# Adding expert outputs to the residual in DRAM instead of to a zeroed buffer, in an encoder block on 8 cores

## The chip, the cores and the metric

The kernel runs on the 8 cores of one Trainium2 chip. Each core takes 2 of the 16 sequences (4096 tokens of 1024 channels) and runs the same program on them; the cores exchange nothing. The metric is the device time in microseconds of the slowest core. Every core has engines of its own: PE (matrix products), DVE (vector), ACT (activations), POOL (GpSimd) and SP (here only an issuer of DMAs), and 16 DMA engines that all its transfers share.

## The reference, cut to what matters

```python
x = x + merged @ w_out                     # stage C; the residual x1
h = rms_norm(x, norm2_g)
x = x + expert_choice_ffn(h, ...)          # stage E
g = sigmoid(rms_norm(x, norm3_g) @ w_ple_gate + b_ple_gate)
e = rms_norm(p @ w_ple, ple_norm_g)
out = rms_norm(x + g * e, final_g)         # stage F

def expert_choice_ffn(h, w_router, w_gate, w_up, w_down):
    aff = softmax(h @ w_router)                        # 16 experts
    top_val, top_idx = top_k(aff.T, 256)               # every expert takes 256 tokens of a sequence
    ...
    ye = (silu(xg @ w_gate) * (xg @ w_up)) @ w_down * top_val
    return zeros((s, d)).at[top_idx].add(ye)           # a token may be taken by several experts, or by none
```

## The kernel before

The work of a core is a row of stages with a barrier (`P.barrier()`) after each. At a barrier every engine waits for the semaphores of all that was issued before it, DMAs included; only the semaphores whose names begin with "cv" (the weight conversion) are left out. The two sequences pass stages A, B and C one after the other, then stages E and F run once over both.

**Stage A** loads x in tiles of 128 tokens, normalises and transposes it, and multiplies by the first 1536 columns of w_in. **Stage B** first loads the other 2048 columns of w_in into the tile `WA` (`load_w`, line 761, eight DMAs on POOL's queue, which turn f32 into bf16), and then runs the depthwise convolution as matrix products (`convB`, L592) and its layer norm. Nothing in stage B reads `WA`; stage C does. **Stage C** computes the gates, w_out and the residual, and for each tile stores x1 to the DRAM tensor `X1` (`x_scr` in the profile) and its norm h2 to `H2` (`h_scr`), 512 KB and 256 KB, both by SP; two tiles `x1t` are used in turn, so that a tile waits for the store two tiles earlier. **Weight conversion** runs beside all this: `convert_weights(2, ...)` (L465) stands once in each of the 24 blocks of 512 tokens of stages A, B and C and issues from POOL four DRAM-to-DRAM DMAs of 1 MB (f32 to bf16, expert weights to `W16`). POOL issues its DMAs in order; the queue of POOL is "software_dynamic" in the profile, that of SP "hardware_dynamic".

**The buffer.** In stage B of the second sequence `zero_acc()` (line 763, L368) issues from SP eight DMAs of 2 MB from a DRAM tensor of zeros to the DRAM tensor `ACC` (`acc_scr`). They carry the semaphore `accz`, for which the barrier after stage B waits.

**Stage E** picks the tokens (top-k on DVE, L838 to L841, more than 200 us in which PE has nothing to do), then for each of 16 experts gathers rows of `H2` (L877), runs the three products (L903, L928) and scatters four tiles of 128 rows (`scatterE`, L942): an indirect DMA on POOL whose `compute_op` adds the rows of `ye` to the rows of `ACC` that `idxT` names. Scatters of one sequence wait for each other.

**Stage F** runs over 32 tiles of 128 tokens. `f_load(i)` loads x1 into `x2[slot]` by SP (L1001), then lets POOL add the rows of `ACC` to that tile with an accumulating DMA (L1002), which waits for the first; a third DMA loads the tile of p (`ptf`, L1004). There are 6 slots; the loads run 5 tiles ahead. `f_stage1` takes the sum of squares on ACT (L437, `h<-x`), POOL makes the reciprocal root of it in two small instructions (L440, L442; `rms_rstd` with `pool_pow`), ACT scales (L1009) and casts p (L1011, `pbf`). `f_stage2` transposes and multiplies on PE; ACT evicts (L1028, L1029). `f_stage3` has two more roots by way of ACT (L437, `x<-e` and `ot<-x`) and POOL, five DVE instructions (L1056 twice, L1064, L1066, L1068), and the store of the tile (`out<-ot`, SP, L1070).

**What sets the order.** Every call of `P.op` names what it reads and writes. A planner (`_schedule_seg`) simulates each stage with estimated costs (`CostProbe`) and writes one fixed order for each engine: of the next 48 operations of an engine, the one that can start first, at a tie the one that was named first; DMAs of one issuer keep their order. Its estimate of a DMA of n bytes is 2.0 + n/150e3 us until it has landed, so 5.5 us for 512 KB, with 1.0 us of POOL or 0.1 us of SP to issue it. On the chip each engine works through its order and waits where an operand is not there yet; what stands behind a waiting instruction waits with it. The rows of stage F show SP's order: each store of a tile is followed by the loads that refill the slot.

Of the kernel before, what the change touches and what calls it, by code (L numbers as in the profile page):

```python
# [6 lines left out]
F32 = mybir.dt.float32  # L7
# [4 lines left out]
ALU = mybir.AluOpType  # L12
# [3 lines left out]
D = 1024  # L16
NSEQ = 2
TOK = NSEQ * S
# [267 lines left out]
def build(debug=False, stop_after=None):  # L286
# [3 lines left out]
    def dram(name, shape, dt, kind):  # L290
        return nc.dram_tensor(name, list(shape), dt, kind=kind).ap()
# [14 lines left out]
    gains = dram("gains", [5, D], F32, "ExternalInput")  # L306
    colpack_d = dram("colpack", [128, 168], F32, "ExternalInput")
    ident_d = dram("ident", [128, 128], F32, "ExternalInput")
    zeros_d = dram("zeros", [512, D], F32, "ExternalInput")
    out = dram("out", [TOK, D], F32, "ExternalOutput")  # L310
    X1 = dram("x1_scr", [TOK, D], F32, "Internal")
    H2 = dram("h2_scr", [TOK, D], BF16, "Internal")
    ACC = dram("acc_scr", [TOK, D], F32, "Internal")
    W16 = [dram("w16_%d" % m, [NE, D, D], BF16, "Internal") for m in range(3)]

    ARENA = 206 * K
# [13 lines left out]
    P = Prog(nc, stack)  # L330
# [10 lines left out]
    idxT = pers.take("idxT", [128, 2, 32], I32)  # L341
# [6 lines left out]
    def dump(name, ap, reads, eng='sp'):  # L348
        if not debug:
            return  # L350
        t = dram("dbg_" + name, list(ap.shape), ap.dtype, "ExternalOutput")
        dbg_outs.append("dbg_" + name)
        P.op('sp', lambda e: e.dma_start(out=t, in_=ap), reads=reads, dma='dbg_' + name)
# [5 lines left out]
         writes=['wr'], dma='su_wr')  # L359
# [2 lines left out]
    P.op('dve', lambda e: e.memset(ones_row[:], 1.0), writes=['ones_row'])  # L362
    P.op('dve', lambda e: e.memset(epsT[:], EPS), writes=['eps'])
    P.op('dve', lambda e: e.memset(mhalf[:], -0.5), writes=['mhalf'])

    def zero_acc():
        for j in range(TOK // 512):
            P.op('sp', lambda e, j=j: e.dma_start(out=ACC[j * 512:(j + 1) * 512, :], in_=zeros_d), writes=[('ACC', j)], dma='accz')  # L368

    gb = Bump(nc, base, 8 * K, 20 * K)  # L370
    g1b = gb.take("g1b", [128, D], F32)
# [48 lines left out]
    def load_w(dst, src, key, nk, eng='pool'):  # L420
        def emit(e):
            return [e.dma_start(out=dst[:, k, :], in_=src[k * 128:(k + 1) * 128, :]) for k in range(nk)]
        P.op(eng, emit, writes=[key], dma='w_' + key if isinstance(key, str) else 'w_' + "_".join(map(str, key)), ndma=nk)
# [3 lines left out]
         writes=['Wpool'], dma='w_Wpool', ndma=4)  # L427
# [147 lines left out]
    def zpadA(i):  # L575
        P.op('dve', lambda e: e.memset(vpad[:, i, 0:15], 0.0), writes=[('vz', i, 0)])
        P.op('dve', lambda e: e.memset(vpad[:, i, 15 + S:VW], 0.0), writes=[('vz', i, 1)])
        P.op('dve', lambda e: e.memset(upad[:, i, 0:8], 0.0), writes=[('uz', i, 0)])
        P.op('dve', lambda e: e.memset(upad[:, i, 8 + S:UW], 0.0), writes=[('uz', i, 1)])
# [98 lines left out]
    def loadC(s, i):  # L678
        xs = i % 4
        rows = slice(s * S + i * 128, s * S + (i + 1) * 128)  # L680
        P.op('sp', lambda e: e.dma_start(out=XTC[xs][:], in_=x[rows, :]), writes=[('xtC', xs)], dma='xtC%d' % xs)
# [53 lines left out]
    for s in range(NSEQ):  # L735
        load_w(WA[:, :, 0:1536], w_in[:, 0:1536], 'WA', 8)
        for i in range(4):
            zpadA(i)
        for b in range(4):
            for tl in range(4):  # L740
                tileA(s, b, tl)
            for jp in range(4):
                transA(s, b, jp)
            for i in range(4):
                pairA(b, i)
            for i in range(4):
                uA(b, i)
            convert_weights(2, ('u', b, 3))
            if b >= 1:
                pool_block(b - 1)  # L750
        pool_block(3)
        if s == 0:
            dump("hT", hT[:], [('hT', b, jp) for b in range(4) for jp in range(4)])
            dump("vpad", vpad[:], [('v', b, i) for b in range(4) for i in range(4)])
            dump("upad", upad[:], [('u', b, i) for b in range(4) for i in range(4)])
            dump("dd", dd[:], [('d', b, i) for b in range(4) for i in range(4)])
        P.barrier()
        if stop_after == 'A':
            stopped = True
            break  # L760
        load_w(WA, w_in[:, 1536:3584], 'WA', 8)
        if s == 1:
            zero_acc()
        for b in range(4):
            for i in range(4):
                convB(b, i)
            convert_weights(2, ('cb', 3))
            lnB(b)
        if s == 0:
            dump("c_act", c_act[:], [('ca', b, i) for b in range(4) for i in range(4)])  # L770
        P.barrier()
        if stop_after == 'B':
            stopped = True
            break
        for i in range(3):
            loadC(s, i)
        for b in range(4):
            for j in range(8):
                gateC(b, j)
            convert_weights(2, ('mg', b % 2, 7))  # L780
            if s == 0 and b == 0:
                dump("mg", mgs[0][:], [('mg', 0, j) for j in range(8)])
            for tl in range(4):
                tileC(s, b, tl)
        P.barrier()
        if stop_after == 'C':
            stopped = True
            break
# [60 lines left out]
    def trix(bk, src):  # L849
        def emit(e):  # L850
# [9 lines left out]
         reads=['idxf'], writes=['idxf'])  # L860
    P.op('dve', lambda e: e.tensor_copy(out=idxT[:], in_=idxf[:]), reads=['idxf'], writes=['idxT'])  # L861
    P.op('act', lambda e: e.activation(out=tvT[:], in_=psf(bv)[:, 0:64].rearrange("p (h c) -> p h c", h=2), func=AF.Copy),
         reads=[('ps', bv)], writes=['tvT'])
# [75 lines left out]
    def scatterE(e_, q):  # L939
        s_, hh = q // 2, q % 2  # L940
        ys = q % 2
        P.op('pool', lambda e: e.indirect_dma_start(  # L942
            out=ACC, out_offset=bass.IndirectOffsetOnAxis(ap=idxT[:, hh, s_ * 16 + e_: s_ * 16 + e_ + 1], axis=0),
            in_=ye[ys][:], in_offset=None, compute_op=ALU.add),
            reads=[('ye', ys, 0), ('ye', ys, 1), 'idxT'], writes=[('ACCs', s_)], dma='sc%d' % ys)

# [29 lines left out]
    x2 = [fb.take("x2_%d" % i, [128, D], F32) for i in range(NS3)]  # L976
# [21 lines left out]
    def f_load(i):  # L998
        slot = i % NS3
        rows = slice(i * 128, (i + 1) * 128)  # L1000
        P.op('sp', lambda e: e.dma_start(out=x2[slot][:], in_=X1[rows, :]), writes=[('x2', slot)], dma='fx1_%d' % slot)  # L1001
        P.op('pool', lambda e: e.dma_start(out=x2[slot][:], in_=ACC[rows, :], accum_op=ALU.add), reads=[('x2', slot)], writes=[('x2', slot)],  # L1002
             dma='fac_%d' % slot)
        P.op('sp', lambda e: e.dma_start(out=ptf[slot][:], in_=p_in[rows, :]), writes=[('ptf', slot)], dma='fpt_%d' % slot)  # L1004

    def f_stage1(i):
# [108 lines left out]
def make_in_maps(inputs, ncores=8):  # L1115
    g = lambda k: np.asarray(inputs[k], dtype=np.float32)
    x = g("x")
    p = g("p")[0]
    conv_w = g("conv_w")[0]
    colpack = np.zeros((128, 168), np.float32)  # L1120
    colpack[:, 0:16] = g("b_gate")[0].reshape(16, 128).T
    colpack[:, 16:140] = conv_w.T.reshape(4, 128, 31).transpose(1, 0, 2).reshape(128, 124)
    colpack[:, 140:144] = g("conv_b")[0].reshape(4, 128).T
    colpack[:, 144:148] = g("conv_ln_g")[0].reshape(4, 128).T
    colpack[:, 148:152] = g("conv_ln_b")[0].reshape(4, 128).T
    colpack[:, 152:160] = g("pool_scale")[0].reshape(8, 128).T
    colpack[:, 160:168] = g("norm3_g")[0].reshape(8, 128).T
    gains = np.stack([g("norm1_g")[0], g("norm2_g")[0], g("norm3_g")[0], g("ple_norm_g")[0], g("final_g")], axis=0)
    shared = {
        "w_in": np.ascontiguousarray(g("w_in")[0]),  # L1130
        "w_conv_out": np.ascontiguousarray(g("w_conv_out")[0]),
        "w_pool": np.ascontiguousarray(g("w_pool")[0]),
        "w_out": np.ascontiguousarray(g("w_out")[0]),
        "w_router": np.ascontiguousarray(g("w_router")[0]),
        "w_exp_gate": np.ascontiguousarray(g("w_exp_gate")[0]),
        "w_exp_up": np.ascontiguousarray(g("w_exp_up")[0]),
        "w_exp_down": np.ascontiguousarray(g("w_exp_down")[0]),
        "w_ple_gate": np.ascontiguousarray(g("w_ple_gate")[0]),
        "w_ple": np.ascontiguousarray(g("w_ple")[0]),
        "b_ple_gate": np.ascontiguousarray(g("b_ple_gate")[0].reshape(1, D)),  # L1140
        "gains": np.ascontiguousarray(gains),
        "colpack": colpack,
        "ident": np.eye(128, dtype=np.float32),
        "zeros": np.zeros((512, D), np.float32),
    }
    maps = []
    for c in range(ncores):
        m = dict(shared)
        m["x"] = np.ascontiguousarray(x[2 * c:2 * c + 2].reshape(TOK, D))
        m["p"] = np.ascontiguousarray(p[2 * c:2 * c + 2].reshape(TOK, 256))  # L1150
        maps.append(m)
    return maps
# [13 lines left out]
```

How the kernel before makes its waits and increments, by code:

```python
                    def run(eh, waits=waits, o=o, sem=sem):  # L245
                        for s_, v_ in waits:
                            eh.wait_ge(sems[s_], v_)
                        r = o.emit(eh)
                        if isinstance(r, (list, tuple)):
                            assert o.dma is not None and len(r) == o.ndma
                            for x in r:
                                x.then_inc(sem, 16)
                        else:
                            assert o.dma is None or o.ndma == 1
                            r.then_inc(sem, 16 if o.dma is not None else 1)
# [8 lines left out]
                def runb(eh, waits=waits):  # L264
                    for s_, v_ in waits:
                        eh.wait_ge(sems[s_], v_)
```

## Time and profile before

| | |
|---|---|
| time, median of 3 runs | 2812.83 us (2805.97 to 2909.51) |
| profiled execution: span of the slowest core (core 6) | 2813.1 us |
| spans of the 8 cores in it | 2762.8 to 2813.1 us |
| PE / DVE / ACT / POOL busy (core 6) | 66% / 43% / 28% / 14% of the span |
| chain that ended last (core 6) | PE 48%, DVE 18%, DMA 17%, no known waiting 7%, unknown queue 4%, ACT 3% |
| moved by DMA (core 6) | 406.59 MB; software_dynamic 52.8% and hardware_dynamic 25.6% of 16 engines' span |

The span runs from the first to the last instruction of a core. The profiled execution's 2813.1 us and the median of the runs are the same within 0.01%, so a sum in the trace's microseconds can be read as a time. The shares are means over stages with different limits; a change to one stage has to be read from that stage.

### The profile page before, as it was taken

How to read it: one execution, taken by the hardware profiler on the slowest of the kernel's cores; microseconds unless marked ns; L12 is line 12 of the kernel's file. 1: busy time of each engine (PE TensorE's matmuls, PEld its weight loads, DVE VectorE, ACT ScalarE, POOL GpSimd, SP SyncE). 2: the span in 40 equal slices, each digit the busy share in tenths (PEclk: the TensorE clock that was granted, in tenths of full speed). 3: DMA queues.
4: the chain of work that ended last, by engine and by line, in shares of the span. 5: the costliest groups of instructions: out<-in, count | busy, mean ns of one | idle time of the engine just before them, and what ended most of it. 6: DMA issues, size and time to landing. Idle time of an engine off the chain costs nothing.

```text
span 2813.1 us, 28142 instructions; the slowest of 8 cores (2762.8 to 2813.1 us)
## 1 busy us (share of the span) xinstructions
PE 1867.2 (66%) x8992; PEld 854.7 (30%) x9160; DVE 1216.4 (43%) x1748; ACT 783.0 (28%) x1257; POOL 400.8 (14%) x513
## 2 busy tenths in 40 slices
PE   0869976676486953567810007989899999928775
PEld 0324333232232421233310004444444444413232
DVE  2467643343357741334349991212121212216665
ACT  2411233343430220233410001211111212127775
POOL 2010000000100100000000001221222121223453
PEclk7979988898798986888955558999999999969887
DMA  9699999976699999999983004686868787566874
GB/s 201 95 107 120 114 124 151 150 132 115 153 121 144 158 113 134 136 137 144 144 157 122 0 0 126 164 232 162 226 176 215 188 206 198 83 153 175 207 185 112
DMA packets 217298, 406.59 MB, mean 145 GB/s; under 512 B 16192, under 2 KB 119360, under 8 KB 216896
## 3 DMA queue, kind: packets, MB, share of 16 engines
q0 software_dynamic: 128352, 188.57, 52.8%
q1 hardware_dynamic: 88800, 216.20, 25.6%
q8 instruction: 76, 1.25, 0.2%
q14 instruction: 70, 0.57, 0.1%
HBM read 450.65 MB, written 192.94 MB: 229 GB/s over the span
## 4 chain that ended last, share of the span: by engine, by line
PE 48%; DVE 18%; DMA 17%; issue 7%; another core or an unknown queue 4%; ACT 3%; POOL 1%; SPq 1%; DVEq 0%; ACTq 0%; POOLq 0%
PE ps L903 15%; PE ps L506 11%; PE ps L928 7%; PE ps L592 5%; DMA x_scr<-x1t 5%; DMA h_scr<-h2t 5%; DMA xtA<-x 3%; DVE ti L839 3%; DVE affT L841 3%; DVE tv L838 3%; PE ps L605 2%; PE ps L642 2%; DMA x<-x_scr 2%; PE ps L671 1%
## 5 line engine op out<-in xcount | busy, mean ns | idle before, releaser
L506 PE MATMUL ps<-hT,WA 128*128 128x512 bf16 x1758 | 413.6, 390 | 77.3 <-DMA WA<-w_in 32.9
L903 PE MATMUL ps<-xgT,we 128*128 128x512 bf16 x2000 | 445.4, 381 | 22.7 <-DVE xgT L897 9.5
L903 PEld LDWEIGHTS ps<-xgT,we 128*128 128x128 bf16 x2048 | 198.9, 98 | 264.1 <-issue 35.4
L592 PE MATMUL ps<-vpad,dg 128*128 128x512 bf16 x970 | 229.8, 397 | 64.4 <-DVE dg L583 63.0
L506 PEld LDWEIGHTS ps<-hT,WA 128*128 128x128 bf16 x1792 | 176.7, 100 | 294.7 <-issue 101.6
L915 DVE TENSOR_TENSOR hidT<-ps,sge 128x512 bf16<-128x512 f32 x128 | 88.5, 691 | 361.0 <-PE ps L903 332.4
L928 PE MATMUL ps<-we,hidT 128*128 128x512 bf16 x1008 | 222.7, 379 | 20.8 <-DVE hidT L915 20.0
L942 POOL DMA_INDIRECT acc_scr<-ye,idxT x64 | 100.9, 1577 | 599.6 <-DVE ye L936 299.8
L914 ACT ACTIVATE sge<-ps 128x512 f32<-128x512 f32 x128 | 76.4, 597 | 344.6 <-PE ps L903 255.5
L1018 PE MATMUL ps<-Wpg,h3T 128*128 128x512 bf16 x496 | 137.5, 423 | 32.9 <-DVE h3T L1049 26.7
L592 PEld LDWEIGHTS ps<-vpad,dg 128*128 128x128 bf16 x992 | 99.5, 101 | 196.5 <-issue 90.7
L853 PE MATMUL ps<-ident_f,tv 32*128 32x32 f32 x4 | 1.0, 394 | 232.1 <-DVE ti L839 232.1
L671 PE MATMUL ps<-Wout,mg 128*128 128x512 bf16 x498 | 131.3, 419 | 22.4 <-DVE mg L660 21.5
L928 PEld LDWEIGHTS ps<-we,hidT 128*128 128x128 bf16 x1024 | 99.1, 98 | 144.5 <-issue 27.4
L583 DVE TENSOR_TENSOR dg<-ident_bf,colpack_s 128x3968 bf16<-128x3968 bf16 x32 | 136.9, 4283 | 11.5 <-PE ps L592 7.0
L642 PE MATMUL ps<-c_act,Wco 128*128 128x512 bf16 x248 | 72.8, 417 | 90.8 <-DMA WA<-w_in 73.7
L465 POOL DMA_DIRECT2D w<-w_exp_gate x32 | 24.1, 759 | 627.8 <-DVE upad L528 159.5
L877 POOL DMA_INDIRECT xg<-h_scr,idxT x64 | 62.2, 971 | 317.0 <-DVE idxT L861 297.9
L706 PE MATMUL ps<-ident_bf,h2t 128*128 128x128 bf16 x256 | 25.4, 259 | 123.0 <-DVE st L436 46.3
L897 DVE COPY xgT<-ps 128x1024 bf16<-128x1024 bf16 x32 | 22.1, 691 | 179.4 <-PE ps L889 179.4
L437 ACT ACTIVATE h2t<-x1t 128x1024 bf16<-128x1024 f32 x32 | 33.8, 1056 | 206.5 <-DMA h_scr<-h2t 102.6
L895 ACT ACTIVATE xgT<-ps 128x1024 bf16<-128x1024 bf16 x32 | 32.6, 1023 | 199.3 <-PE ps L889 199.3
(142 smaller groups left out, 2452.8 us busy)
## 6 DMA issues: line engine op xcount, KB each, us to landing
we<-w SPq DMA_DIRECT2D x384, 256.0 KB, 6.9
w<-w_exp_gate POOLq DMA_DIRECT2D x32, 1024.0 KB, 67.7
w<-w_exp_up POOLq DMA_DIRECT2D x32, 1024.0 KB, 74.6
w<-w_exp_down POOLq DMA_DIRECT2D x32, 1024.0 KB, 78.8
xtA<-x SPq DMA_DIRECT2D x40, 512.0 KB, 11.3
x_scr<-x1t SPq DMA_DIRECT2D x32, 512.0 KB, 19.9
x<-x_scr SPq DMA_DIRECT2D x32, 512.0 KB, 6.0
x<-acc_scr POOLq DMA_DIRECT2D x32, 512.0 KB, 7.7
```

The source lines that it names most:

```text
L506: r = e.matmul(psf(bk), lhsT=W[:, k, c0:c0 + 128], rhs=hT[:, k, b * 512:(b + 1) * 512], start=(k == 0), stop=(k == 7))
L583: P.op('dve', lambda e: e.tensor_tensor(out=dg[sl][:], in0=ident_bf[:].unsqueeze(1).broadcast_to([128, 31, 128]), in1=colpack[:, C_CW + i ...
L592: r = e.matmul(psf(bk), lhsT=dg[sl][:, k, :], rhs=vpad[:, i, b * 512 + k: b * 512 + k + 512], start=(k == 0), stop=(k == 30))
L642: r = e.matmul(psf(byc), lhsT=Wco[:, i, j * 128:(j + 1) * 128], rhs=c_act[:, i, blk], start=(i == 0), stop=(i == 3))
L671: r = e.matmul(psf(bo), lhsT=mg[:, k, tl * 128:(tl + 1) * 128], rhs=Wout[:, k, h * 512:(h + 1) * 512], start=(k == 0), stop=(k == 7))
L838: P.op('dve', lambda e: e.max(out=tv[:, c8], in_=affT[:]), reads=['affTw'] + [('affT', i4) for i4 in range(4)], writes=[('tv', r_)])
L839: P.op('dve', lambda e: e.max_index(out=ti[:, c8], in_max=tv[:, c8], in_values=affT[:]), reads=[('tv', r_), 'affTw'], writes=[('ti', r_)])
L903: r = e.matmul(psf(bk), lhsT=W[:, k, f * 128:(f + 1) * 128], rhs=xgT[:, k, :], start=(k == 0), stop=(k == 7))
L915: P.op('dve', lambda e: e.tensor_tensor(out=hidT[:, f, :], in0=psf(bu), in1=sge[s2][:], op=ALU.mult), reads=[('ps', bu), ('sge', s2)], wri ...
L928: r = e.matmul(psf(bk), lhsT=hidT[:, f, q * 128:(q + 1) * 128], rhs=Wd[:, f, h * 512:(h + 1) * 512], start=(f == 0), stop=(f == 7))
L942: P.op('pool', lambda e: e.indirect_dma_start(out=ACC, out_offset=bass.IndirectOffsetOnAxis(ap=idxT[:, hh, s_ * 16 + e_: s_ * 16 + e_ + 1] ...
L1018: e.matmul(psf(bg_), lhsT=h3T[s2][:, k * 128:(k + 1) * 128], rhs=Wpg[:, k, h * 512:(h + 1) * 512], start=(k == 0), stop=False)
```

## The change

The rows of an expert are added to `X1` itself. With that the tensor of zeros, `ACC`, its zeroing in stage B of the second sequence and the accumulating load in stage F are gone; stage F's load of x1 brings the finished sum. The scatters keep their number, size, indices and queue. Nothing else is edited; the planner makes its orders anew from the shorter list.

```diff
-    zeros_d = dram("zeros", [512, D], F32, "ExternalInput")
...
-    ACC = dram("acc_scr", [TOK, D], F32, "Internal")
...
-    def zero_acc():
-        for j in range(TOK // 512):
-            P.op('sp', lambda e, j=j: e.dma_start(out=ACC[j * 512:(j + 1) * 512, :], in_=zeros_d), writes=[('ACC', j)], dma='accz')
...
         load_w(WA, w_in[:, 1536:3584], 'WA', 8)
-        if s == 1:
-            zero_acc()
...
         P.op('pool', lambda e: e.indirect_dma_start(
-            out=ACC, out_offset=bass.IndirectOffsetOnAxis(ap=idxT[:, hh, s_ * 16 + e_: s_ * 16 + e_ + 1], axis=0),
+            out=X1, out_offset=bass.IndirectOffsetOnAxis(ap=idxT[:, hh, s_ * 16 + e_: s_ * 16 + e_ + 1], axis=0),
             in_=ye[ys][:], in_offset=None, compute_op=ALU.add),
...
         P.op('sp', lambda e: e.dma_start(out=x2[slot][:], in_=X1[rows, :]), writes=[('x2', slot)], dma='fx1_%d' % slot)
-        P.op('pool', lambda e: e.dma_start(out=x2[slot][:], in_=ACC[rows, :], accum_op=ALU.add), reads=[('x2', slot)], writes=[('x2', slot)],
-             dma='fac_%d' % slot)
         P.op('sp', lambda e: e.dma_start(out=ptf[slot][:], in_=p_in[rows, :]), writes=[('ptf', slot)], dma='fpt_%d' % slot)
```

## Rows read from the trace of the kernel before

**Rows 1.** The cores: span and mean granted TensorE clock.
```profile
core 6: 2813.1 us, clock 0.847
core 7: 2806.8 us, clock 0.856
```

**Rows 2.** Chain that ended last, core 6, 1020 to 1110 us: start, length, what.
```profile
1027.33 73.50 another core or an unknown queue
```

**Rows 3.** Waits, 820 to 1130 us: core 6, then core 7 (total, times, longest).
```profile
DVE st L436 <- DMA WA<-w_in: 59.4, 1, 59.4
...
DVE st L436 <- DMA WA<-w_in: 33.5, 1, 33.5
```

**Rows 4.** Timeline of POOL, core 6, at stage B's start: first and second sequence.
```profile
201.98 0.75 POOL L465 DMA_DIRECT2D w<-w_exp_up  x1 [18.06 <-issue]
...
947.86 0.75 POOL L465 DMA_DIRECT2D w<-w_exp_up  x1 [91.72 <-issue]
948.75 4.25 POOL L422 DMA_DIRECT2D WA<-w_in  x8
```

**Rows 5.** DMA queues, core 6, 872 to 950 us: packets, MB, share of 16 engines.
```profile
q1 hardware_dynamic: 259, 11.80, 83.0%
q0 software_dynamic: 987, 0.99, 18.6%
```

**Rows 6.** Timeline of SP's DMA issues, core 7: the first of each stage.
```profile
379.60 6.22 SPq L681 DMA_DIRECT2D xtC<-x  x3
715.64 85.93 SPq L477 DMA_DIRECT2D xtA<-x  x16
...
1086.67 6.36 SPq L681 DMA_DIRECT2D xtC<-x  x3
1441.71 926.43 SPq L814 DMA_DIRECT2D we<-w  x384
2480.02 0.33 SPq L987 DMA_DIRECT2D pgb<-gains  x1
```

**Rows 7.** Windows, core 6: engines busy (instructions), granted clock, DMA share, GB/s.
```profile
540.00:707.00 167.00, 114.41 (x600) 52.63 (x609) 62.99 (x135) 64.22 (x102) 5.95 (x8) 0.86 0.74 130
...
1280.00:1450.00 170.00, 110.40 (x571) 51.28 (x579) 60.75 (x127) 59.22 (x94) 5.94 (x8) 0.83 1.03 146
```

**Rows 8.** The scatters' line L942, core 6: issue to landing.
```profile
DMA to landing us min/median/max: 6.2/9.5/12.1
```

**Rows 9.** Groups, core 6, stage F: the accumulating load; its waits stand last.
```profile
L1002 POOL DMA_DIRECT2D x<-acc_scr x32 | 28.4, 887 | 80.3 <-DMA x<-x_scr 64.1 <-ACT pbf L1011 4.7 <-ACT ot L437 3.5
```

**Rows 10.** Chain that ended last, core 6, 2600 to 2626 us.
```profile
2604.53 1.29 DVE ot L1068
...
2606.40 5.25 DMA x<-x_scr
...
2613.75 1.30 DVE ot L1068
```

**Rows 11.** DMA queues, core 6, 2487 to 2515 us, where stage F fills its slots.
```profile
q0 software_dynamic: 644, 2.38, 42.6%
```

**Rows 12.** Timeline of SP's stores, core 7, stage F: the first and the last six.
```profile
2530.68 0.34 SPq L1070 DMA_DIRECT2D out<-ot  x1
...
2752.42 45.43 SPq L1070 DMA_DIRECT2D out<-ot  x6
```

**Rows 13.** Windows of stage F (PE, PEld, DVE, ACT, POOL): core 7, then core 6.
```profile
2480.00:2806.80 326.80, 215.32 (x1024) 86.99 (x1024) 191.59 (x328) 213.48 (x385) 134.50 (x224) 0.84 0.65 171
...
2515.00:2550.00 35.00, 29.42 (x151) 12.63 (x155) 20.96 (x43) 32.11 (x55) 14.46 (x27) 0.88 0.40 103
2550.00:2760.00 210.00, 157.06 (x735) 63.36 (x748) 138.20 (x231) 153.88 (x280) 99.56 (x168) 0.87 0.78 193
```

**Rows 14.** Timeline of ACT, core 6, end of stage F: two tiles after the last load.
```profile
2783.68 1.06 ACT L437 ACTIVATE ot<-x 128x1024 f32<-128x1024 f32 x1 [0.21 <-DVE x L1066]
...
2792.14 1.06 ACT L437 ACTIVATE ot<-x 128x1024 f32<-128x1024 f32 x1 [1.85 <-DVE x L1066]
```

More of the change, by code:

```diff
@@ L1143, in make_in_maps @@
         "ident": np.eye(128, dtype=np.float32),
-        "zeros": np.zeros((512, D), np.float32),
     }
```

## The prediction

> **What bounds the kernel now.** I read the cores first, because the time is that of the slowest: core 6 ends at 2813.1 us, core 7 at 2806.8, at nearly the same clock [rows 1]. A gain on one core counts only until another is last, so I sum on both. Then the chain of waits: in the stretch where the second sequence passes from stage B to stage C it has one piece of 73.50 us that no engine explains [rows 2]. The waits name it: DVE's first instruction of stage C stands 59.4 us behind the load of WA on core 6, and 33.5 us on core 7 [rows 3]. (The rest of the 73.50 us is stage B's own tail on DVE and ACT, during which PE has nothing to do.) POOL's timeline shows why that load is late: between the two halves of one conversion, where the program has no wait, POOL stood 91.72 us, and only then issued WA's eight DMAs; at the same place in the first sequence it stood 18.06 us [rows 4]. The queues show what ran meanwhile: SP's queue, which holds the zeroing, took 83.0% of the 16 DMA engines and POOL's 18.6% [rows 5]. So POOL could not hand over descriptors while the zeros were written.
>
> Stage E (1038.3 us on core 7, the issue of L814 to that of L987 [rows 6]) holds the top-k and the experts' products, and the change leaves both alone. Stage F (326.8 us on core 7) has no engine that is full: ACT, the busiest but for PE's overlapping work, has 213.48 us of work in it [rows 13]. There POOL waits 64.1 us for x1 tiles before it may issue the accumulating load [rows 9], and the chain goes through that wait: DVE finishes a tile, SP stores it and loads into the slot, the load takes 5.25 us, POOL issues behind it, and only then comes the root for which DVE's next tile stands, 9.22 us after the one before (2613.75 - 2604.53) [rows 10]. The root is two tiny instructions, but POOL works in order and the accumulating load stands ahead of them.
>
> **The change, part by part.**
>
> *The zeroing goes (stage B, second sequence).* SP loses eight DMAs; it has nothing else there. POOL's stall should shrink from 91.72 to about the 18.06 us of the first sequence [rows 4], so WA is issued some 74 us earlier, more than the 59.4 or 33.5 us by which it is late. The wait goes to zero, and the end of stage B's own work is late next. Bounds: 0 if the stall is the conversions' own, the whole wait if not; I take the whole, as the first sequence has the same conversions and no such wait. Core 6: -59.4; core 7: -33.5 [rows 3].
>
> *Stage C, second sequence.* On core 7 it takes 1441.71 - 1086.67 = 355.0 us, in the first sequence 715.64 - 379.60 = 336.0 us [rows 6]. The DMA engines had drained in the second half of the first one (share 0.74), but not of the second (1.03) [rows 7], where conversions that the zeros held up were still to be moved. The stores of x1 and h2, for which the tiles wait, share the engines with them. Without the zeros I expect the first sequence's length: -19.0 us on core 7. Bounds: 0 to -19.0; I take -19.0, because the row with the drained engines is the same stage with the same loads. This brings core 7 to 2806.8 - 33.5 - 19.0 = 2754.3. Core 6 has at least its 59.4, thus at most 2753.7, so core 7 is the one to follow.
>
> *The scatters go to X1.* 64 DMAs as before, same rows, same queue; a median of 9.5 us, 6.2 to 12.1 [rows 8]. X1 has the shape of ACC. I take 0. Bounds: where a scatter is waited for, it can cost or gain what the spread allows, about 3 us each way; four tiles in succession at the end of stage E make that 12 us either way. No wait is added: the barrier after stage C covers the stores of x1.
>
> *Stage F loses 32 accumulating loads.* POOL loses 28.4 us of issuing and the 64.1 us of waiting [rows 9]; the DMA engines lose 16 MB.
> First the filling of the slots, 28 us (2487 to 2515) in which POOL's queue took 42.6% of the engines [rows 11]: at most 28 x 0.426 = 12 us go, at least 0 if the six loads on SP's queue set it alone. I take 10.
> Then the pace. On core 7 the stores go from 2530.68 to 2752.42 + 45.43 = 2797.85 us [rows 12], 31 steps of 8.62 us. The floor is ACT's work, 213.48/32 = 6.67 us a tile [rows 13]. How near the planned order can come to it shows where the loads were not yet waited for: from 2515 to 2550 us ACT was busy 32.11 of 35 us (92%), from 2550 to 2760 only 153.88 of 210 (73%) [rows 13]. So 6.67/0.92 = 7.27, say 7.3 us. The other bound is the pace of the last tiles, after all loads are in: 8.46 us from ot to ot (2792.14 - 2783.68) [rows 14]. I take 7.3 for the 26 steps up to the tail, as the stretch of 35 us has all stages of the pipeline running and the tail has not: 26 x (8.62 - 7.30) = 34 us. The tail keeps its length. Stage F: -44 us, bounds 0 + 4 (26 x 0.16) and 12 + 26 x 1.95 = 63. What is late next is ACT itself, and the tiles of p, for which ACT waits at their old places.
>
> **The sum** on core 7: 2806.8 - 33.5 - 19.0 - 0 - 44 = 2710.3. On core 6 it is at most 2813.1 - 59.4 - 44 = 2709.7. I predict **2710 us**, 3.7% less. The profiled 2813.1 us and the median 2812.83 us are one time for this purpose.
>
> **The rivals.**
> (1) *Stage F is not set by the loads.* Its planned order is a ping-pong of ACT, POOL and DVE, which goes no faster than the tail does: 4 us from the pace, 10 from the filling or nothing. For it: the tail's 8.46 us is almost the present 8.62 [rows 12, 14]. Against: ACT's 92% before the loads matter. Time: 2754.3 - 14 = 2740, or 2754 with nothing.
> By the Trainium skill (DMA: Bandwidth & Descriptors, "Issuing engines are not separate DMA queues") all issuers' DMAs run on the same 16 engines, and issuing from several engines only saves the time to issue. By that alone, taking the load from POOL gives back issue time of an engine with slack, which is rival 1's end, 2754; the rows of POOL's wait go against it, since here the issue is held in order before other work.
> (2) *Stage C keeps its excess*, because it stems from the faster second stage A and not from the zeros: 2806.8 - 33.5 - 44 = 2729. For it: I have no row that separates the two. Against: the drained engines of rows 7. With rival 1 as well: 2759.
> (3) *The change does not free WA.* POOL's queue is full of conversions by itself, and its stall stays: stage B and C give nothing, 2813.1 - 44 = 2769 on core 6. Against: 18.06 us in the first sequence [rows 4].
> (4) *Slower: ACT stands before the loads.* The planner now believes a tile is there 5.5 us after its load, where it counted both transfers before. It may place the sum of squares (ACT, L437) of a far tile that early, in front of work for the tile at hand; ACT then waits for a load that was only issued after the store of the tile before, and the turn is serial: 8.46 (tail) + 0.6 (store to load) + 5.25 (load) + 1.1 (the square itself) = 15.4 us a tile [rows 10, 14]. Against 7.3 that is 8.1 us for each tile so placed; all 26 make 2710 + 211 = 2921. From 12 or 13 tiles on (103/8.1) the whole gain is gone, and from 20 it is over 2% slower. Against: the planner believes ACT is the fullest engine, and at a tie takes older work first.
>
> **How the numbers follow.** Forecast 0.58; rival 1 0.18; rival 2 0.12, both together 0.06; rival 3 0.04; rival 4 0.02. About 2% can be told from no change here, so 2757 us is the border. Forecast, rival 1 and rival 2 lie below it: 0.88. Both together and rival 3 lie within 2%: 0.10. Slower 0.02. The range goes down to 2675 (stage F's 63 us instead of 44, the scatters' 12 and a few us of core spread) and up to 2760, which takes in rival 1 and 2 alone and together.
>
> **What would show it.** Right: the wait for WA at the second B/C border is gone on all cores and POOL's stall there is below 40 us; stage C's two lengths are within 5 us; in stage F no DMA of POOL, store to store 7.3 us, ACT above 85% busy up to the tail. Wrong: a wait for WA that is still there (rival 3); second stage C some 19 us longer than the first (rival 2); store to store above 8.2 us with POOL and DVE waiting for each other (rival 1); ACT waiting for x1 tiles with some 5 us each, many times (rival 4); scatters that land later than 12 us (the sum's zero).

## The result, and the profile after

| | before | after |
|---|---|---|
| times of the runs that are compared | 2805.97, 2812.83 us | 2714.04, 2729.25 us |
| ratio of these, with its 95% interval | | 0.9684 (0.9613 to 0.9756) |
| profiled span of the slowest core | 2813.1 us (core 6) | 2727.7 us (core 3) |

The change makes the kernel faster by 3.2%, about 89 us; the forecast was 2710 us, 3.7%. The median over all four runs after, 2763.47 us, is no measure of the change: in two of them the cores of one die showed a lower granted clock than the other, and these are left out here and in every ratio below.

The cores that answer to [rows 1] (span, granted clock):

```profile
core 3: 2727.7 us, clock 0.859
...
core 7: 2713.3 us, clock 0.869
```

All of them are shorter, and another core is now the last. Where the time went is read from three lengths, each from SP's first DMA of a stage, as in [rows 6]. On core 7:

```profile
703.94 80.70 SPq L471 DMA_DIRECT2D xtA<-x  x16
1036.18 7.59 SPq L675 DMA_DIRECT2D xtC<-x  x3
1377.77 920.92 SPq L806 DMA_DIRECT2D we<-w  x384
2408.58 0.33 SPq L979 DMA_DIRECT2D pgb<-gains  x1
```

From the second sequence's stage A to stage E it is 673.8 us (1377.77 - 703.94), where it was 726.1 (1441.71 - 715.64). Stage F is 304.7 us (to the core's end at 2713.3), where it was 326.8. The same three lengths, as means over the 8 cores of each profiled execution, with two more of stage F (its start to the first store; the mean step between the first 27 stores):

| us | second A, B, C | stage E | stage F | to first store | step |
|---|---|---|---|---|---|
| before | 725.5 | 1035.7 | 324.0 | 49.9 | 8.48 |
| after | 660.0 | 1037.9 | 304.4 | 39.5 | 8.28 |

**Stages B and C.** POOL's timeline on core 6 answers to [rows 4]: the stall between the two halves of one conversion is back to the first sequence's length, and WA's load follows it.

```profile
882.49 0.75 POOL L459 DMA_DIRECT2D w<-w_exp_up  x1 [19.38 <-issue]
883.38 4.25 POOL L416 DMA_DIRECT2D WA<-w_in  x8
```

19.38 us instead of 91.72, on the other cores 16 to 32. No core has a wait for WA at the passage from B to C.

Core 6 is not the rule, though. Before the change the same stall was 16 to 26 us on four cores and 60 to 123 us on the other four, and WA was 28 to 59 us late on all eight; core 3, which stood longest (123.2 us), was late by no more (33.9 us) than core 7, which stood 21.02 us:

```profile
888.66 0.75 POOL L465 DMA_DIRECT2D w<-w_exp_up  x1 [21.02 <-issue]
```

On core 7 WA was late although POOL had issued it at 889.54 us: its eight DMAs took long to land. From issue to landing on core 7, before and after:

```profile
DMA to landing us min/median/max: 156.7/169.0/193.3
...
DMA to landing us min/median/max: 58.6/70.6/90.1
```

Before, the loads took a median of 168 to 177 us on the four cores that issued them first, by 890 us, and 71.2 us on core 3, which issued them last, at 985 us. So what the zeroing took away was the service of POOL's queue; the long stall before the issue is one form of it, and not what made WA late on every core. The windows that answer to [rows 7], here core 3 (busy by engine, clock, DMA share, GB/s; the rows before are of core 6), show the second half of stage C in both sequences:

```profile
540.00:711.00 171.00, 119.67 (x614) 54.43 (x612) 63.63 (x137) 64.78 (x105) 5.95 (x8) 0.85 0.74 128
1200.00:1377.00 177.00, 122.21 (x624) 55.70 (x624) 65.87 (x145) 65.91 (x105) 5.94 (x8) 0.83 0.74 131
```

The DMA engines now drain in the second one as they do in the first: 0.74 both times, where the second had 1.03. In the mean over the cores, stages A and B of the second sequence went from 370.2 to 333.8 us and its stage C from 355.2 to 326.1 us; the first sequence's stage C took 332.0 us before and 332.9 after.

**Stage F.** The group of POOL's root instruction shows what POOL stands for now (busy and mean ns, then the idle time and who ended it), core 3:

```profile
L434 POOL TENSOR_SCALAR st<-st 128x1 f32<-128x1 f32 x96 | 34.3, 357 | 174.0 <-ACT ot L431 78.3 <-ACT h L431 56.0 <-ACT x L431 38.4
```

Only ACT, whose sums the roots need, and no DMA, where the accumulating load stood for 64.1 us [rows 9]. But the stores come hardly faster, and ACT is not full:

```profile
2461.37 0.34 SPq L1060 DMA_DIRECT2D out<-ot  x1
...
2678.09 42.00 SPq L1060 DMA_DIRECT2D out<-ot  x6
```

```profile
2450.00:2678.00 228.00, 182.04 (x895) 75.08 (x894) 158.74 (x261) 183.20 (x327) 98.68 (x162) 0.90 0.40 136
```

26 steps take 216.7 us, 8.34 us each (core 3); ACT is busy 183.20 of 228 us, 80%. The chain, core 3, tells what one such turn is made of:

```profile
2559.31 1.40 DVE e L1046 x2
...
2561.95 0.69 DVE h3T L1039
...
2562.78 3.35 PE ps L1008 x8
...
2572.76 1.73 PE ps L1008 x8
```

PE waits for a transposed tile (`h3T`) whose copy stands on DVE behind work for an older tile. The eight products that follow the gap take 3.35 us, the same eight without a gap 1.73; the granted clock in these two stretches is 0.55 and 1.00, so PE's gap is paid twice. ACT then waits for PE, and DVE for ACT. No transfer is in this; it is the order in which each engine does its work.

### The profile page after: what moved, and what is told of

Read it like the earlier page. It is cut to its first block, busy times and chain, and to the rows that moved or that the text cites. A ratio compares the mean times of both kernels' runs of the same rounds, so it can differ in the third digit from the quotient of the medians.

```text
span 2727.7 us, 28242 instructions; the slowest of 8 cores (2678.6 to 2727.7 us)
## 1 busy us (share of the span) xinstructions
PE 1892.8 (69%) x9160; PEld 859.8 (32%) x9160; DVE 1219.7 (45%) x1748; ACT 787.4 (29%) x1257; POOL 382.1 (14%) x481
## 4 chain that ended last, share of the span: by engine, by line
PE 54%; DVE 18%; DMA 14%; issue 6%; ACT 4%; another core or an unknown queue 1%; POOL 1%; SPq 0%; DVEq 0%; ACTq 0%; POOLq 0%
PE ps L895 17%; PE ps L500 12%; PE ps L920 7%; PE ps L586 6%; DMA x_scr<-x1t 5%; DMA h_scr<-h2t 5%; PE ps L1008 3%; DVE ti L831 3%; DMA xtA<-x 3%; DVE affT L833 3%; DVE tv L830 3%; PE ps L599 2%; PE ps L636 2%; PE ps L665 1%; DMA x_scr<-ye,idxT 1%
## 5 line engine op out<-in xcount | busy, mean ns | idle before, releaser
L500 PE MATMUL ps<-hT,WA 128*128 128x512 bf16 x1792 | 420.0, 391 | 75.6 <-DMA WA<-w_in 30.4
L895 PE MATMUL ps<-xgT,we 128*128 128x512 bf16 x2048 | 451.3, 382 | 18.2 <-DVE xgT L889 11.2
L934 POOL DMA_INDIRECT x_scr<-ye,idxT x64 | 101.0, 1578 | 610.4 <-DVE ye L928 279.9
L665 PE MATMUL ps<-Wout,mg 128*128 128x512 bf16 x512 | 136.9, 428 | 21.5 <-DVE mg L654 21.5
L669 DVE TENSOR_TENSOR x1t<-ps,xtC 128x512 f32<-128x512 f32 x48 | 32.9, 687 | 130.5 <-DMA x_scr<-x1t 86.4
```

The source lines that it names most:

```text
L500: r = e.matmul(psf(bk), lhsT=W[:, k, c0:c0 + 128], rhs=hT[:, k, b * 512:(b + 1) * 512], start=(k == 0), stop=(k == 7))
L665: r = e.matmul(psf(bo), lhsT=mg[:, k, tl * 128:(tl + 1) * 128], rhs=Wout[:, k, h * 512:(h + 1) * 512], start=(k == 0), stop=(k == 7))
L895: r = e.matmul(psf(bk), lhsT=W[:, k, f * 128:(f + 1) * 128], rhs=xgT[:, k, :], start=(k == 0), stop=(k == 7))
L934: P.op('pool', lambda e: e.indirect_dma_start(out=X1, out_offset=bass.IndirectOffsetOnAxis(ap=idxT[:, hh, s_ * 16 + e_: s_ * 16 + e_ + 1], ...
```

## The experiments

There are ten further runs, in three groups (1 to 4, 5 to 8, 9 and 10); the times of a group stand beside runs of the kernel before on the same chip. The lengths are means over the 8 cores, taken as in the table above.

**1. The zeroing alone, put back.** `zero_acc()` and its call in stage B, as before, to a DRAM tensor that nothing else uses:

```diff
         load_w(WA, w_in[:, 1536:3584], 'WA', 8)
+        if s == 1:
+            zero_acc()
```

> The changed kernel with the zeroing alone put back: in stage B of the second sequence SP writes the same eight DMAs of 2 MB of zeros to a DRAM tensor that nothing reads. Stage F stays without accumulating loads. Theory 1 (the zeros hold up POOL's queue, so WA comes late and stage C inherits the conversions): POOL's stall at the start of that stage is back at some 90 us (the changed kernel shows 16 to 32), DVE's wait for WA is back at 28 to 60 us on every core, and the time is 55 to 70 us above the changed kernel's, near 2785. Theory 2 (most of the gain of stages B and C came from the accumulating loads' absence, from other DRAM addresses or from chance between runs): less than 25 us above the changed kernel.

Measured: 0.9922 of the kernel before (0.9886 to 0.9957). Second A, B, C 727.7 us, as before the change; stage F 303.5 us, as after it. The wait for WA is back on all cores (29.2 to 42.3 us), and the queues of core 7, 879 to 950 us, look as in [rows 5] (packets, MB, share of 16 engines):

```profile
q1 hardware_dynamic: 226, 10.35, 81.9%
q0 software_dynamic: 963, 0.97, 21.5%
```

Theory 1 holds for the time and for the wait: all that stages B and C gained was the zeroing's. Its first step does not. POOL's stall was 18 to 73 us rather than 90, and on four cores 18 to 22 us, no more than without the zeroing, while WA was 29 to 42 us late there too. What comes back on every core is the time that WA's DMAs need to land: a median of 122 to 175 us, where the changed kernel has 59 to 71.

**2. The accumulating loads alone, put back.** They add rows of the zeros, so that stage F has the operations, and the planned order, of the kernel before:

```diff
         P.op('sp', lambda e: e.dma_start(out=x2[slot][:], in_=X1[rows, :]), ...
+        P.op('pool', lambda e: e.dma_start(out=x2[slot][:], in_=zeros_d[(i % 4) * 128:(i % 4 + 1) * 128, :], accum_op=ALU.add), ...
```

> The changed kernel with the 32 accumulating loads of stage F alone put back, each adding rows of the tensor of zeros to the tile, in place of the rows of the old buffer; no zeroing. The planner then makes stage F's order of the kernel before. Theory 1 (stage F gave about 20 us, the rest came from stages B and C): time 15 to 25 us above the changed kernel's, near 2742; stage F 320 to 327 us, store to store 8.6 us. Theory 2 (the gains overlap, for instance because a core that comes early into stage F meets others still in stage E): 0 to 10 us above. The sum of this run's loss and of the zeroing's should be the whole gain of 88 us if the two parts are independent.

Measured: 0.9789 (0.9739 to 0.9839). Stage F 327.7 us, step 8.57 us, 51.5 us to the first store; second A, B, C 653.2 us. By the ratios run 2 is some 30 us above the changed kernel, more than Theory 1's 15 to 25, and 23 us by the length of stage F. Runs 1 and 2 lose 2.4 and 1.05 hundredths of the time before, together 3.4 against the 3.2 of the change, within the intervals. Run 1 leaves stage F as it is after the change, run 2 leaves the second A, B, C as it is: nothing shows that one part acts on the other.

**3. The kernel before, with the zeroing moved** behind the loads of the first two experts, beside the top-k:

```diff
-        if s == 1:
-            zero_acc()
...
     load_expert(0)
     load_expert(1)
+    zero_acc()
...
-            reads=[('ye', ys, 0), ('ye', ys, 1), 'idxT'], writes=[('ACCs', s_)], ...
+            reads=[('ye', ys, 0), ('ye', ys, 1), 'idxT'] + [('ACC', j) for j in range(TOK // 512)], writes=[('ACCs', s_)], ...
```

> The kernel before with the zeroing only moved: the same eight DMAs are issued by SP in stage E, behind the loads of the first two experts, where DVE picks the tokens for over 200 us and the DMA engines are idle; the scatters wait for them. Theory 1 (the zeroing cost what it did by its place, beside the conversions and the load of WA): the gain of stages B and C comes without any other part of the change, time 55 to 70 us below the kernel before, near 2747, with no wait of a scatter or gather for the zeros. Theory 2 (the bytes cost their time wherever they are moved): less than 20 us below the kernel before.

Measured: 0.9841 (0.9748 to 0.9933), 45 us less by the middle of a wide interval. The lengths are clearer: second A, B, C 656.4 us (69 less than before), stage E 1032.2 us (no more than before), stage F 326.3 us. The zeros were issued on core 6 at

```profile
1418.88 5.81 SPq L368 DMA_DIRECT2D acc_scr<-zeros  x8
```

some 206 us before the first gather (1624.61 us), had all landed 89 us or less after their issue, and nothing waited for them. The same 16 MB cost nothing there: it was the place, not the bytes.

**4. The planner's costs in stage F as the trace has them.** Same work, another order:

```diff
+            if self.measured and name in ('dma_start', 'indirect_dma_start'):
+                self.cost += 0.45
+                self.lat = max(self.lat, 4.0 + free * shape[0] * DTSIZE.get(out.dtype, 4) / 400e3)
+            elif self.measured and name == 'matmul':
+                self.cost += 0.03 + free / 2560.0
...
+                if self.eng == 'pool':
+                    self.cost += 0.34 if name == 'tensor_scalar' else 0.6
+                elif self.eng == 'act':
+                    self.cost += 0.06 + free * 0.00094
...
+                else:
+                    self.cost += 0.1 + free * 0.00108
```

> The changed kernel; in stage F alone the planner's costs are those of the trace (ACT 1.0 us for 1024 columns instead of 1.28, DVE 1.2, a root on POOL 0.94 instead of 0.4, a load of 512 KB 5.3 us and of 128 KB 4.3 us until landing), so that it writes another order for each engine; the work is the same. Theory A (stage F, at 8.35 us from store to store, is set by the fixed order that the planner made with wrong costs: engines wait for each other in places that need no wait): 7.2 to 7.8 us from store to store, stage F 280 to 290 us, time 15 to 25 us below the changed kernel's. Theory B (it is set by the work: ACT's 6.7 us a tile, and PE's that is granted the lower clock after each gap, whatever the order): within 8 us of the changed kernel, store to store 8.1 us or more.

Measured: 0.9621 (0.9555 to 0.9687). Stage F 276.0 us, step 7.27 us. The window of core 3 from the first store to the last ones (2450 to 2637 us here) has ACT at 167.72 of 187 us, 90%, and PE at a granted clock of 0.95 instead of 0.90:

```profile
2450.00:2637.00 187.00, 159.80 (x818) 66.65 (x819) 143.76 (x242) 167.72 (x306) 91.21 (x153) 0.95 0.50 163
```

Theory A. The changed kernel's stage F is held by the order, and the pace that the forecast took (7.3 us) is there once the order is right.

**5. The zeroing in small pieces.** Run 1 with `max_dma_last_dim=1024` in its eight DMAs.

> As the run with the zeroing alone put back, but each DMA of 2 MB is cut by the issuer into elements of at most 1024 floats (4 KB); bytes, place and queue are the same. In that earlier run SP's queue moved 10.35 MB in 226 packets (46 KB each) and took 81.9% of the engines while POOL's queue, with packets of 1 KB, got 21.5%. Theory P (POOL is held up by the size of the packets, since each engine serves a packet of the one queue and then of the other): with packets of 4 KB POOL's queue gets over 40% of the engines while the zeros run, its stall falls below 50 us, DVE's wait for WA falls below 15 us on most cores, and the time is at least 25 us below that earlier run's. Theory Q (the bytes need their time, whatever their pieces): POOL's stall stays above 65 us, the wait for WA at 28 to 60 us, the time within 12 us of that run's.

Measured: 1.0186 (1.0114 to 1.0259), slower than the kernel before. Both expectations of the time missed. The queues of core 0, 870 to 960 us, and the waits there, 1000 to 1230 us:

```profile
q0 software_dynamic: 5574, 6.15, 67.5%
q1 hardware_dynamic: 5013, 5.10, 32.1%
```

```profile
DVE st L436 <- DMA acc_scr<-zeros: 176.7, 1, 176.7
```

The packets came out at 1 KB, not 4. POOL's queue had 67.5% of the engines, its stall was 13 to 37 us on all cores, and nothing waits for WA: that much is Theory P. But now the zeros are the slow ones, SP was at their issue for 244 to 292 us, and the barrier after stage B waits for them. The Trainium skill (DMA: Bandwidth & Descriptors, "Queues, rings and completion order") says that each DMA engine takes the queues that have work in turn, packet by packet. With packets of equal size the two queues' counts are near each other here (5574 and 5013; from 960 to 1050 us the ratio is 1.00 to 1.24 on all cores), as the rule has it; with packets of 46 KB against 1 KB the counts of run 1 are 963 and 226, not equal, but the bytes go to the large packets, ten to one. The second stage C of this run took only 288.3 us, 38 less than after the change; that the conversions were done while stage B waited for the zeros is a likely reason (the DMA share in it is 0.55 to 0.75 on core 3, against 0.74 to 1.06 after the change), not a tested one.

**6. The measured costs, with the accumulating loads put back.** Runs 2 and 4 together (for the accumulating load 0.9 us of POOL and 7.2 us to its landing).

> The changed kernel with the accumulating loads of stage F put back (from the tensor of zeros) and with the planner's costs as measured in stage F (for the accumulating load 0.9 us of POOL and 7.2 us until landing). Theory A (the old order was bad, with or without the loads; once the planner knows the loads' landing, POOL does not stand in front of them any more): stage F 280 to 292 us, store to store 7.3 to 7.7 us, within 12 us of the changed kernel with measured costs. Theory C (the accumulating loads themselves cost the time, and the good order can use the freedom only without them): stage F above 305 us, store to store 8.2 us or more.

Measured: 0.9647 (0.9581 to 0.9712); stage F 288.4 us, step 7.67 us, 48.4 us to the first store. Theory A, with a rest for the loads: POOL still waits 26.1 us for x1 tiles before it issues them (core 6; 64.1 before [rows 9]). Stage F is thus known in all four forms:

| stage F, us | planner's costs | measured costs |
|---|---|---|
| with accumulating loads | 327.7 (run 2) | 288.4 (run 6) |
| without | 302.9 (run 7) | 275.6 (run 8) |

The planner makes an order of its own for each of the four. The loads cost 25 us with the one set of costs and 13 with the other; the planner's own costs are worth 27 to 39 us against the measured ones. The larger part of stage F's slack was never the loads'.

**7 and 8. The changed kernel and the one of run 4, side by side.**

> The changed kernel itself, again, beside the kernel with measured planner costs on one chip. Expected: 0.968 of the kernel before, stage F 300 to 310 us, store to store 8.3 us.

> The changed kernel with the planner's costs as measured in stage F, again, beside the changed kernel on one chip. Theory A: 20 to 30 us below the changed kernel (stage F 276 us against 304), 0.958 to 0.961 of the kernel before, the two intervals apart. Theory B: within 8 us of the changed kernel.

Measured: 0.9679 (0.9634 to 0.9723), stage F 302.9 us, step 8.24; and 0.9597 (0.9547 to 0.9647), stage F 275.6 us, step 7.25. By the middles the two are 23 us apart, as Theory A has it; the intervals of the two ratios still touch, though the stage's lengths on the 8 cores (293 to 306, and 273 to 278 us) are apart. The version with measured costs is the fastest of all that ran.

**9 and 10. Which costs make the order bad.** One execution each, with parts of the measured costs.

> The changed kernel; of the planner's costs in stage F only those of POOL's two root instructions are as measured (0.94 us together instead of 0.40). If the order of the changed kernel is bad mainly because the planner takes the roots for cheap and puts what needs them too close behind: stage F below 285 us (the full set of measured costs gave 276, the planner's own costs 303). If the roots matter little: above 297 us.

> The changed kernel; of the planner's costs in stage F only those of ACT, DVE and PE are as measured (ACT 1.0 us for 1024 columns instead of 1.28, and so on), POOL's roots and the loads stay as the planner has them. If the order is bad mainly because the planner takes ACT for fuller than it is: stage F below 285 us. If the roots or the loads' landing are the cause: above 297 us.

Measured: stage F 292.6 us (step 8.09) with the roots alone, 294.9 us (8.14) with ACT, DVE and PE alone. Both lie between the two limits named: each gives some 8 to 10 of the 27 us, and neither of these two parts is the whole cause. What the loads' landing times give alone was not tried.

## Why the forecast came out where it did

*The zeroing hides WA's load* was right in its result: the wait is gone on all cores, and run 1 brings it back alone. The way there was too narrow. The forecast had POOL's stall delay the issue, "so WA is issued some 74 us earlier"; on core 7, whose wait it summed, the stall was 21.02 us before and 16.11 after, and the issue moved from 889.54 to 866.45 us, of which 12 us are an earlier start of the second sequence. There WA came in time because it landed in 70.6 us instead of 169.0. The sign that was named, a stall below 40 us, had been true of four cores before the change.

*Stage C's second length falls to the first's* was right in kind: the DMA engines drain. As a size it was not. On core 7 the second stage C came to 341.6 us beside a first of 330.5, a gain of 13.4 us where 19.0 was forecast, and the sign "within 5 us" holds on two cores only; in the mean it fell to 326.1, below the first's 332.9, a gain of 29.1. That stages A to C of core 7 together lost 52.2 us against 52.5 forecast is luck: A and B gave 38.8 there instead of 33.5, C so much less. The mean over 8 cores is 65.5 (36.4 and 29.1). Rival 2, the excess as stage A's, is out: in run 1 the second stage C is back at 358.4 us with the zeros.

*The scatters at no cost* was right as far as the lengths show. On cores 3, 6 and 7 they land in a median of 8.7 to 10.1 us and at most 11.6 after the change. Stage E is 1035.7 us before and 1037.9 after in the mean; the 1030.8 to 1052.4 of single cores after are wider than the 1034.0 to 1038.3 before. Core 3, the slowest, had 1043.2. Run 1's cores reach 1058.1, those of run 8, which scatter to the same tensor, 1040.3 at most. What draws single cores out was not found.

*The filling of stage F's slots*, 10 us, was measured at 10.4 (49.9 to 39.5).

*The pace of stage F is the step that failed*: "as the stretch of 35 us has all stages of the pipeline running", 7.3 us a tile, 34 us in 26 steps. It became 8.28 us, and 26 x (8.48 - 8.28) is 5 us. (The forecast's 8.62 is the mean of all 31 steps; up to the tail core 7 took 8.53, so that 34 should have been 32.) The rest of stage F's 19.6 us came from the tail, 4 us. The 35 us in which ACT was 92% busy were those after the filling, when six tiles lay ready. Without any accumulating load the stage is fast in the same place and slows down behind it all the same; core 7 after the change, the two stretches that follow the filling:

```profile
2436.00:2471.00 35.00, 31.39 (x167) 13.20 (x166) 26.46 (x43) 31.59 (x55) 15.76 (x27) 0.97 0.34 117
2471.00:2506.00 35.00, 28.27 (x134) 11.66 (x133) 24.37 (x43) 27.23 (x48) 14.29 (x24) 0.85 0.47 150
```

ACT is busy 31.59 us in the first (90%) and 27.23 in the second (78%); on cores 3 and 6 the same two stretches show 85 and 86%, then 78 and 81%. So the fast stretch was no measure of a pace without the loads. In the steady part the engines meet in the order that the planner fixed with its own costs, and such an order binds with the loads (327.7 us, 288.4 with measured costs) or without (302.9 and 275.6). Rival 1 named this and had the size of it (14 us for the stage; 20 measured), and the forecast had put it at 0.18. The chain through the accumulating load [rows 10] was real, but a second, nearly as long chain lay beside it; a chain tells which wait ended last and not how far behind the next one is. That second chain could be read from the tail, 8.46 us without any load [rows 14], against 8.53 with them.

The rule of the Trainium skill (DMA: Bandwidth & Descriptors, "Issuing engines are not separate DMA queues"), from which rival 1's end of no gain at all was taken, does not settle the case: with one set of planner's costs the loads on POOL cost 25 us.

*Rival 3* (WA late without the zeros) and *rival 4* (ACT in front of x1's loads) did not happen: no core waits for WA, and ACT waits in stage F for no x1 tile.

In sum, on means: 65.5 + 19.6 - 2.3 = 82.8 us; on the slowest core 2813.1 - 2727.7 = 85.4. Against these means the forecast's terms for core 7 were 13 too small in stages B and C and 24 too large in stage F. Core 7 itself ended at 2713.3 us where the sum gave 2710.3, and that is luck too: of its 93.5 us, 11.7 fell in the first sequence and 7.5 in stage E, where the change takes nothing away and where core 7 differs from run to run by more (its first sequence took 671 to 727 us in the ten runs).

## What to carry to other kernels

A bulk transfer that nobody needs for 700 us is not free if it runs where the DMA engines are full; moved to a stage where they idle it cost nothing, so look at its place before its bytes. When a wait is on the chain, ask what the engines behind it would do without it: a stretch where the wait does not occur may be fast for another reason, and a stretch at the end that has no such wait is a second witness. Where a planner lays down the order, its costs are part of the kernel: measured ones gave stage F 27 us with no instruction changed.

## What was not expected of the hardware

Two queues on the same DMA engines do not share them by need. With packets of 46 KB the zeroing took 81.9%, and on the same core the loads of WA, in a queue with packets of 1 KB, took a median of 133.0 us to land instead of 70.6 (run 1, core 7); with 1 KB the zeroing itself fell to 32.1% of the engines and its eight 2 MB DMAs to a median of 118.8 us from issue to landing on core 0, and the kernel was 1.9% slower than the kernel before. Cutting a transfer fine to spare the others was the worst of the three ways tried.
